# The depthwise convolution tap by tap on VectorE, the rotary rotation as a partition shuffle, and a new order of the work

**Profile.** The page is one execution under the profiler, slowest core; times in us unless marked ns, Lnnn a source line. Parts: engine busy times, 40 slices in busy tenths (PEclk is TensorE's granted clock), DMA queues, the critical chain, the costliest instruction groups (busy, mean ns, idle before and its releaser), DMA issues.

```text
span 2272.5 us, 59994 instructions; the slowest of 8 cores (2261.3 to 2272.5 us)
## 1 busy us (share of the span) xinstructions
PE 2070.0 (91%) x21400; PEld 1223.3 (54%) x21400; DVE 1192.6 (52%) x2130; ACT 1613.5 (71%) x1953; POOL 609.1 (27%) x618
## 2 busy tenths in 40 slices
PE   4668999999999999999999899999998999999996
PEld 1335555555556555655565455655564555654553
DVE  0464456574557554556557545764485455623232
ACT  2242789579985988688877888688975898564552
POOL 1212233232232232222233222332142213313222
...
GB/s 255 224 160 73 30 50 25 76 66 18 27 55 62 40 32 27 66 48 28 27 58 75 20 32 37 71 50 23 13 71 71 13 23 46 75 199 129 128 110 57
DMA packets 103555, 152.84 MB, mean 67 GB/s; under 512 B 39268, under 2 KB 76260, under 8 KB 103014
## 3 DMA queue, kind: packets, MB, share of 16 engines
...
...
## 4 chain that ended last, share of the span: by engine, by line
PE 75%; issue 6%; ACT 6%; DVE 6%; DMA 3%; POOL 1%; DVEq 0%; POOLq 0%; SPq 0%; ACTq 0%
PE ps_f L965 37%; PE ps_av L965 24%; PE ps_s L965 14%; ACT Et L1187 3%; DMA wa<-w_ada 2%; DMA xt<-xs 1%; ACT L1187 1%; DVE avs L1436 1%; DVE I L1532 1%; DVE att_b L1476 1%; ACT M L1187 1%; ACT A L1187 1%; PE ps_f L1101 0%; DVE rt L1383 0%; DVE rden L1449 0%
## 5 line engine op out<-in xcount | busy, mean ns | idle before, releaser
L1187 ACT ACTIVATE Et<-ps_s 128x1024 bf16<-128x1024 f32 x1168 | 1144.2, 1031 | 483.8 <-PE ps_s L965 477.8
L965 PE MATMUL ps_av<-vh,Et 128*128 128x129 bf16 x9216 | 727.4, 222 | 19.7 <-DVE avs L1436 17.9
L965 PEld LDWEIGHTS ps_av<-vh,Et 128*128 128x128 bf16 x9216 | 530.5, 98 | 265.0 <-issue 259.5
L965 PE MATMUL ps_s<-qT,kT 64*128 64x256 bf16 x4608 | 454.0, 275 | 58.6 <-ACT Et L1187 44.6
L965 PEld LDWEIGHTS ps_s<-qT,kT 64*128 64x128 bf16 x4608 | 136.2, 94 | 283.8 <-issue 209.8
L897 POOL TENSOR_TENSOR M<-A 128x512 f32<-128x512 f32 x112 | 127.6, 1139 | 363.8 <-ACT A L1187 359.7
L965 PE MATMUL ps_f<-hT,wq 128*128 128x512 bf16 x896 | 217.0, 387 | 6.0 <-DVEq L669 4.1
L965 PE MATMUL ps_f<-wq,hT 128*128 128x128 bf16 (+1 forms) x2304 | 158.6, 227 | 3.2 <-DVE vp L1415 1.8
L965 PEld LDWEIGHTS ps_f<-wq,hT 128*128 128x128 bf16 x2304 | 144.5, 99 | 15.5 <-issue 8.1
L863 POOL TENSOR_TENSOR kT<-rt,rt 128x512 bf16<-128x512 f32 x64 | 88.1, 1377 | 229.3 <-DVE rt L1388 213.2
L965 PE MATMUL ps_f<-wO,mt 128*128 128x512 bf16 x600 | 138.8, 384 | 0.5 <-DVE yt L1581 0.5
(11 more groups left out here) (151 smaller groups left out, 2530.3 us busy)
## 6 DMA issues: line engine op xcount, KB each, us to landing
...
wa<-w_ada POOLq DMA_DIRECT2D x8, 1536.0 KB, 11.0
...
```

What stands on the lines that cost most here:

```text
L965: return e.matmul(out, lhsT=lhsT, rhs=rhs, start=start, stop=stop, skip_group_check=skip)
L1187: return e.activation(out=out, in_=in_, func=func, scale=scale, bias=bias)
```

**Starting point.**

- time, median of 3 runs: 2272.7 us (2271.69 to 2273.05)
- profiled execution, its own time: 2274.06 us
- its span, slowest core (all: 2261.3 to 2272.5): 2272.5 us
- mean granted TensorE clock of the 8 cores: 0.977 to 0.979
- TensorE busy: 2070.0 us, 91%
- ScalarE busy: 1613.5 us, 71%; 83 table loads, 106.5 us
- VectorE busy: 1192.6 us, 52%
- GpSimd busy: 609.1 us, 27%
- VectorE, cast `qb` of the rotation (L1381), x96: 66.0 us, 688 ns each
- VectorE, cosine product (L1383), x96: 65.4 us, 681 ns each
- VectorE, sine product (L1388), x96: 65.8 us, 685 ns each
- VectorE, eviction of the convolution with its bias (L1518), x72: 53.8 us, 747 ns each
- VectorE, diagonal taps `wD` (L1493), x40: 12.6 us
- GpSimd, product of two 128x512 f32 (L897), x112: 127.6 us, 1139 ns each
- GpSimd, rotation's sum into `kT` (L863), x64: 88.1 us, 1377 ns each

**Reference program.**

```python
h = rms_norm(x, g_pre) * (1.0 + scale) + shift
q, k, v, g_att, x_lru, g_lru = split(h @ w_in)
q, k = axial_rope(q), axial_rope(k)            # latents only
o = softmax(q1 k1') v - lam * softmax(q2 k2') v   # 8 heads, 512 cached keys + 4096 latents
att = rms_norm(o, g_subln) * (1 - lam_init) * silu(g_att)

def rot(x, pos):                               # in axial_rope, halves of 16 channels
    return concatenate([x1 * cos - x2 * sin, x1 * sin + x2 * cos])

def centred_conv(x, w, b):                     # x_lru, per channel, along the tokens
    y = b
    for j in range(CONV_WIDTH):
        y = y + xp[:, j:j + T] * w[j]

r, i = sigmoid(u @ w_r + b_r), sigmoid(u @ w_i + b_i)   # u = centred_conv(x_lru), both directions
log_a = -8 * r * softplus(-lru_lam)
h_t = exp(log_a) * h_(t-1) + sqrt(-expm1(2 log_a)) * i * u
out = concatenate([att, (h_forward + h_backward) * silu(g_lru)]) @ w_out
y = x + gate * rms_norm(out, g_post)
```

**Patch.** The C, KS and QS fills and their matrices are gone from TensorE. VectorE makes each convolution chunk with five operations, a product with tap and bias and four fused multiply-adds that read the input `xl` shifted by one token each; the order has them as Ca (two taps), Cb (two) and Cc (one). For the rotation VectorE swaps groups of 16 partitions with `stream_shuffle` from PSUM into `rt2` and multiplies with the cosine into `rt1`; GpSimd multiplies `rt2` with the sine and adds. The written orders of all engines are new; two places of two of them are shown.

```diff
+TAPS = [2, 0, 1, 3, 4]
...
 PE_ORDER = """
...
-566 CK4.0b; 568 I4.5b K4.0a; 570 KS4.0b V4.0a; 571 K4.1b; 572 V4.1a KS4.1b; 574 K4.2a; 575 C4.0b KS4.2a; 578 V4.2b K4.3a; 579 G4.0b KS4.3a;
...
+566 I4.4b; 567 K4.0a R4.5b; 569 V4.0a I4.5b; 570 K4.1a; 572 V4.1b K4.2a; 574 G4.0b; 575 V4.2a; 576 K4.3b; 578 V4.3a K4.4b;
...
 DVE_ORDER = """
...
-530 finish3.6 PT4.1; 532 gated4.0; 537 X4.3; 538 gated4.1; 539 C4.4; 542 gated4.2; 543 X4.2; 545 C4.3 X4.1 scan4.0; 547 X4.0;
...
+500 scan3.11; 502 Cc4.5 gated3.12 lru_out3.1; 503 X4.1; 507 LG3.2; 508 lru_out3.2; 510 gated3.13 Ca4.4 X4.0; 511 Cb4.4;
+512 avs3.5 Cc4.4 Q4.1; 514 finish3.5; 515 LG3.3; 516 squares3.2; 517 scan3.12; 519 apply3.2; 521 scan3.13; 522 MT3.2 prompt_states3.0;
...
+        def conv_ops(j, c):
+            return 5 * (9 * j + C_ORDER.index(c) + 1)
...
             def load_table(r):
                 if r >= 2:
-                    kind, h, n = ROPES[r - 2]
-                    read_out(e, SWAP[kind], h, n)
+                    e.wait_ge(s_p_rope, r - 1)
...
             def rope_add(kind, h, g):
-                r = RIDX[SWAP[kind], h, g]
+                r = RIDX[kind, h, g]
                 read_out(e, kind, h, g)
+                e.wait_ge(s_d_tab[r % 2], 16 * (r // 2 + 1))
+                e.tensor_tensor(rt2, rt2, tab[r % 2][:, 1, :], ALU.mult).then_inc(s_p_sin, 1)
                 if h > 0:
-                    if kind == "KS":
+                    if kind == "K":
                         e.wait_ge(s_pe_S, NU * (h - 1) + 2 + 18 * 7 + 3 + 2 * g + 1)
                     else:
                         e.wait_ge(s_pe_S, NU * (h - 1) + 2 + 18 * (2 * g + 2))
-                dst = qT[:, g * 512:(g + 1) * 512] if kind == "QS" else kT[:, 512 + g * 512:512 + (g + 1) * 512]
+                dst = qT[:, g * 512:(g + 1) * 512] if kind == "Q" else kT[:, 512 + g * 512:512 + (g + 1) * 512]
+                e.wait_ge(s_p_sin, r + 1)
                 e.tensor_tensor(dst, rt1, rt2, ALU.add).then_inc(s_p_rope, 1)
...
             def chunk_bf16(j, c):
-                read_out(e, "C", j, c)
...
-            def rope_swap(k, kind, h, g):
-                read_out(e, SWAP[kind], h, g)
-                mm(fbank(k), pmat, qb, True, True).then_inc(s_pe_fill, 1)
...
-            def lru_conv(k, j, c):
-                read_out(e, "X", j, 8 if c == 8 else max(c - 1, 0))
-                e.wait_ge(s_v_wD, j + 1)
-                if c < 8:
-                    for tp in range(5):
-                        x = mm(fbank(k), wD[:, tp, :], xl[:, c * 512 + tp:c * 512 + tp + 512], tp == 0, tp == 4)
-                else:
-                    for s in range(2):
-                        for tp in range(5):
-                            x = mm(fbank(k)[:, s * 256:(s + 1) * 256], wD[:, tp, :], xl[:, 4100 + s * 260 + tp:4100 + s * 260 + tp + 256],
-                                   tp == 0 and s == 0, tp == 4, True)
                 x.then_inc(s_pe_fill, 1)
...
             def rope_first(kind, h, g):
+
                 k, r = FIDX[kind, h, g], RIDX[kind, h, g]
                 written(e, kind, h, g)
                 if r > 0:
-                    pk, ph, pg = ROPES[r - 1]
-                    written(e, SWAP[pk], ph, pg)
                     e.wait_ge(s_p_rope, r)
-                e.tensor_copy(qb, fbank(k))
+                e.stream_shuffle(rt2, fbank(k), [i ^ 16 for i in range(32)])
                 e.wait_ge(s_d_tab[r % 2], 16 * (r // 2 + 1))
                 e.tensor_tensor(rt1, fbank(k), tab[r % 2][:, 0, :], ALU.mult).then_inc(s_evac[FBANK[k]], 1)
-
-            def rope_second(kind, h, g):
-                k, r = FIDX[kind, h, g], RIDX[SWAP[kind], h, g]
-                written(e, kind, h, g)
-                e.tensor_tensor(rt2, fbank(k), tab[r % 2][:, 1, :], ALU.mult).then_inc(s_evac[FBANK[k]], 1)
...
-            def taps(j):
-                if j > 0:
-                    written(e, "C", j - 1, 8)
-                for tp in range(5):
-                    x = e.tensor_scalar(wD[:, tp, :], ident, lvec[:, j, tp:tp + 1], None, ALU.mult)
-                x.then_inc(s_v_wD, 1)
...
             def take_x(j, c):
                 k = FIDX["X", j, c]
                 written(e, "X", j, c)
                 if j > 0:
-                    written(e, "C", j - 1, 8 if c == 8 else 0)
+                    e.wait_ge(s_v_uf, conv_ops(j - 1, 8 if c == 8 else 0))
...
-            def take_conv(j, c):
-                k = FIDX["C", j, c]
-                written(e, "C", j, c)
+            def conv_taps(j, c, taps):
+
                 if c == 8:
-                    e.wait_ge(s_v_iu, NDC * j + PIECE[0, 0] + 1)
-                elif c < 4:
-                    e.wait_ge(s_v_iu, NDC * j + PIECE[c + 4, 1] + 1)
-                elif j > 0:
-                    e.wait_ge(s_v_iu, NDC * (j - 1) + (13 if c == 4 else PIECE[c - 4, 0]) + 1)
-                e.tensor_scalar(uf[uslot(c)], fbank(k), lvec[:, j, 5:6], None, ALU.add).then_inc(s_evac[FBANK[k]], 1)
+                    shifted = lambda tp: xl[:, 4100:4620].rearrange("p (a b) -> p a b", a=2)[:, :, tp:tp + 256]
+                    u = uf[uslot(c)].rearrange("p (a b) -> p a b", a=2)
+                else:
+                    shifted = lambda tp: xl[:, c * 512 + tp:c * 512 + tp + 512]
+                    u = uf[uslot(c)]
+                for tp in taps:
+                    if tp == 2:
+                        read_out(e, "X", j, 8 if c == 8 else max(c - 1, 0))
+                        if c == 8:
+                            e.wait_ge(s_v_iu, NDC * j + PIECE[0, 0] + 1)
+                        elif c < 4:
+                            e.wait_ge(s_v_iu, NDC * j + PIECE[c + 4, 1] + 1)
+                        elif j > 0:
+                            e.wait_ge(s_v_iu, NDC * (j - 1) + (13 if c == 4 else PIECE[c - 4, 0]) + 1)
+                        e.tensor_scalar(u, shifted(tp), lvec[:, j, tp:tp + 1], lvec[:, j, 5:6], ALU.mult, ALU.add).then_inc(s_v_uf, 1)
+                    else:
+                        e.wait_ge(s_v_uf, conv_ops(j, c) - 5 + TAPS.index(tp))
+                        e.scalar_tensor_tensor(u, shifted(tp), lvec[:, j, tp:tp + 1], u, ALU.mult, ALU.add).then_inc(s_v_uf, 1)
```

More of the change, by code:

```diff
@@ L63 @@
[L63 to L70, removed]
@@ new lines @@
+196 G1.2b; 199 R1.6a X2.7b I1.6a; 202 X2.6b R1.7a; 204 I1.7b; 207 X2.5a R1.8b; 210 I1.8a; 216 X2.4b; 218 R1.9a; 220 Q2.1b I1.9a; 222 R1.10a;
+225 I1.10b X2.3a; 226 R1.11a; 229 MT1.2b I1.11a; 232 X2.2b G1.3a; 239 LG1.1b; 244 R1.12a; 247 I1.12b X2.1a; 248 LG1.2a; 251 R1.13b;
+254 I1.13a X2.0b; 255 LG1.3b; 257 Q2.2a; 259 G1.4a; 262 MT1.3b; 263 R2.0a; 266 LG1.4b; 269 I2.0a; 273 CK2.0b; 274 K2.0a;
+277 R2.1b V2.0a K2.1b; 278 I2.1a; 280 V2.1b R2.2a; 281 K2.2b I2.2a; 284 V2.2b K2.3a; 285 G2.0b; 286 V2.3a; 287 K2.4a; 289 V2.4b K2.5a;
@@ new lines @@
+391 I3.0b; 395 LG2.3a; 398 R3.1b; 401 LG2.4a; 404 Q3.2b; 406 I3.1a; 408 MT2.3b; 409 R3.2b X3.8a; 410 I3.2b; 414 G2.4a; 419 CK3.0b; 421 K3.0a;
+423 V3.0b K3.1a; 426 R3.3b V3.1a K3.2b; 427 I3.3a; 429 V3.2b R3.4a; 430 K3.3b I3.4a; 433 G3.0b V3.3a; 434 K3.4b; 435 V3.4a K3.5b; 437 R3.5a;
+438 V3.5b I3.5a; 439 K3.6b; 441 V3.6a MT2.4b; 443 K3.7a; 444 V3.7b; 448 R3.6a; 451 Q3.3b MT3.0a; 454 I3.6b; 457 X4.7a G3.1b;
+460 R3.7a X4.6b I3.7a; 463 R3.8b PK4.0a; 464 I3.8b; 467 PQ4.0a; 468 LG3.0b; 470 PT4.0a; 473 R3.9a; 476 X4.5b I3.9a; 478 R3.10b;
@@ new lines @@
+4 X0.7 K0.2 apply0.0; 5 V0.2 K0.3; 7 MT0.0 X0.6 Ca0.7; 8 V0.3 Cb0.7 K0.4 Cc0.7; 9 V0.4; 10 K0.5; 11 V0.5 X0.5 Ca0.6; 12 K0.6 Cb0.6;
+13 V0.6 Cc0.6; 14 K0.7; 15 V0.7; 18 gate0.1; 19 X0.4 Ca0.5; 20 avs0.2 Cb0.5; 21 Q0.1; 23 Cc0.5; 24 gated0.0 finish0.2; 25 X0.3 Ca0.4;
+27 gated0.1; 28 Cb0.4 Cc0.4; 29 X0.2; 30 Ca0.3 gated0.2 Cb0.3; 32 X0.1 Cc0.3 Ca0.2 Q0.2; 33 X0.0; 34 Cb0.2; 36 scan0.0; 38 avs0.3 Cc0.2;
+39 finish0.3; 41 Ca0.1; 42 squares0.1; 43 Cb0.1; 44 X0.8; 45 Cc0.1; 46 gated0.3 apply0.1; 48 Ca0.0; 50 MT0.1 Cb0.0 scan0.1; 52 Cc0.0;
@@ new lines @@
+53 gate0.2 scan0.2; 54 Q0.3; 56 avs0.4 finish0.4; 59 gated0.4; 64 Q1.0 gated0.5 PK1.0; 65 PQ1.0; 66 scan0.3; 67 scan0.4; 69 LG0.0 scan0.5;
+70 PT1.0; 73 avs0.5; 74 gated0.6; 75 PT1.1; 76 finish0.5 squares0.2; 78 Q1.1; 79 gated0.7; 80 apply0.2; 82 X1.7; 83 gated0.8 MT0.2;
+84 Ca0.8 Cb0.8; 86 Cc0.8; 87 scan0.6; 88 X1.6 gate0.3 scan0.7; 90 X1.5 scan0.8; 92 avs0.6 finish0.6; 94 X1.4 lru_out0.0; 96 gated0.9;
+97 X1.3; 101 gated0.10; 105 X1.2 gated0.11 Ca1.7; 107 Cb1.7; 108 Cc1.7 Ca1.6 scan0.9; 110 avs0.7 LG0.1 Cb1.6; 112 finish0.7;
@@ new lines @@
+113 Cc1.6 squares0.3; 115 Q1.2; 116 Ca1.5 gated0.12; 117 Cb1.5; 119 apply0.3 gate0.4 Cc1.5; 120 X1.1; 121 MT0.3 scan0.10;
+124 lru_out0.1 scan0.11; 127 LG0.2 avs0.8; 128 CK1.0 finish0.8; 129 lru_out0.2; 130 K1.0; 131 gated0.13 Ca1.4 Cb1.4; 132 V1.0;
+133 Cc1.4 scan0.12; 134 LG0.3; 135 K1.1 scan0.13 V1.1 prompt_states0.0; 136 K1.2; 137 lru_out0.3 V1.2; 138 LG0.4 K1.3 lru_out0.4;
+140 gate1.0 V1.3; 141 K1.4; 143 V1.4; 144 K1.5; 146 avs0.9 finish0.9 V1.5 gated1.0 K1.6; 147 avs1.0 Ca1.3; 148 avs1.1 Cb1.3;
@@ new lines @@
```

(82 more changed lines are left out.)

413 lines of the change are left out of this document (155 added, 258 removed).

**Predicted.** TensorE was taken to bound the kernel, with ScalarE the next limit. 99 us of matmuls taken off it, less about 16 us for exposed exponentials and late evictions, gave a gain of 83 us: 2190 us, range 2150 to 2235.

**After the run.** Faster: a run takes 0.51% less time than it did.

| | before | after |
|---|---|---|
| time, median | 2273.2 us | 2262.4 us |
| ratio of the times, 95% interval | | 0.9949 (0.9938 to 0.9959) |
| spans of the 8 cores | 2261.3 to 2272.5 us | 2242.0 to 2265.3 us |
| mean granted TensorE clock by core | 0.977 to 0.979 | 0.958 to 0.969 |
| TensorE busy, slowest core | 2070.0 us | 2000.3 us |

What follows compares the result with a forecast made beforehand.

Steps and rivals of the forecast that it cites:

- The sign: Whole kernel: faster by over 0.2% at a chance of 0.93, within 0.2% at 0.02, slower by over 0.2% at 0.05.
- The work taken off TensorE: Convolution and rotation matmuls on TensorE: 416 full ones worth 90 us and 80 half-wide ones 9, together 99 us.
- I take off about 16 us: Deduction from the 99 us: a shorter TensorE queue exposes ScalarE's exponentials, and a fuller VectorE queue evicts accumulators later.
- Neither engine is full: VectorE, at some 61% of a shorter span, and GpSimd, near a third, were both said to have room.
- VectorE's sum, 1340 us: VectorE's work: 280 us of convolution operations added, eviction, taps and sine product removed, net +148 us, from 1193 to about 1340.
- GpSimd's product: GpSimd gains 96 sine products at 1.139 us, 109 us, and stays near a third; nothing was deducted for them.
- the rotation's longer chain: Rotation on VectorE and GpSimd: its new chain of 3.9 us fits between K fills two or more steps of about 1.9 us apart.
- The clock: TensorE's granted clock: given as 1.00 in two typical stretches of 142 us; no term for a change of it.
- The strongest way to the other side: VectorE's in-order convolutions delay 80 accumulator copies and 112 gate pieces by 0.7 us each: 134 us, ending near 2300; slower 0.05.

**Why the prediction was wrong in size, and what the runs put in its place.**

The forecast was 2190 us, with a range of 2150 to 2235; measured were 2262.4 us, a ratio of 0.9949 (0.9938 to 0.9959). The sign was right, the size a seventh of the forecast.

**Main cause.** TensorE did lose matmuls worth some 99 us, but it then waited for VectorE and ScalarE, and after such waits it ran at a lower clock. Its waits for VectorE grew from 70.2 to 109.9 us and those for ScalarE from 59.9 to 100.3. Behind the first stands the work that the change put on GpSimd and VectorE. With GpSimd's 96 sine products left out, the kernel after gains 42 us (ratio 0.9763), the largest single step; with three of the five convolution operations a chunk left out on VectorE it gains 28 us (0.9825). A third share is ScalarE's, whose work the change did not touch: with a tanh in place of its square roots, and so 80 table loads gone, the kernel after gains 29 us (0.9823) and the kernel before nothing (1.0001). Taps and table loads together give 76 us, more than their sum, so the shares are not terms to be added; each hides part of another.

**The work taken off TensorE: right, as far as the runs show.** 496 matmuls at 0.216 us and at half that were put at 99 us. TensorE's busy time fell from 2070.0 to 2000.3 us; 2070.0 - 99 = 1971, and the other 29 us are by this estimate the same matmuls at a lower clock. Against 70 us less of busy time stand 62.5 us more idle (265.0 against 202.5), and 70 - 62.5 leaves the 7 us by which the slowest core's span fell. With the three taps and the table loads gone, the change is worth 88 us against the kernel before without the table loads.

**"I take off about 16 us" for exposed ScalarE and late evictions: the term that was mis-sized.** Both mechanisms were named, and were most of the result. TensorE's waits for exponentials went from 44.6 to 83.9 us, those for the `avs` copies, which free the attention accumulators, from 20.4 to 39.7, those for `att_b`, the gated attention output, from 11.1 to 24.2. The step assumed that work taken off the busiest engine comes back unless the next one is full. It is not so here: with four of five convolution matmuls left out of the kernel before and nothing added anywhere, 62 us less on TensorE gave 22 us (0.9904), and the wait for exponentials grew from 44.6 to 63.3 us. The matmuls had been the cover under which ScalarE did its bursts.

**"Neither engine is full", said of VectorE and GpSimd: the step that failed.** VectorE's mean load, 62% where 61% were forecast, says nothing of where in its queue an `avs` copy stands when TensorE needs it. At 449 to 456 us of the slowest core's trace two such copies stand behind a rotation and two convolution operations, and TensorE is idle 2.66 and 2.49 us. The convolution alone, in one block of five operations and in the old order, made the kernel 72 us slower (1.0319). That the new order, with the block split, is why the whole change did not lose is likely, but no run separates the two.

**VectorE's sum, 1340 us: 76 us too small.** It took durations from a kernel in which GpSimd did less; without the sine products the sum comes to 1359.1 us, so that 57 of the 76 are theirs. The five convolution operations cost 307.6 us, not 280, and operations that the change leaves alone got longer, `att_b` from 426 to 569 ns and the scaling of `avs` from 311 to 403.

**GpSimd's product was priced at nothing: wrong.** GpSimd did stay near a third, at 33%, but the product took 1389 ns and not 1139, and it costs by its load, not by its place: moved behind the rotation's sum, where nothing reads it, it left the time at 2262.7 us. And the rotation's part of the change alone, in the old order, made the kernel 8 us slower (1.0035) though it takes some 21 us off TensorE and 61 us off VectorE. That the rotation's longer chain would fit between the K fills was right: VectorE's shuffles waited for GpSimd's sum 6.3 us in all.

**The clock: not in the sum.** The cores had a granted clock of 0.977 to 0.979 before and have 0.958 to 0.969 after. The 29 us are an estimate for the slowest core, whose clock is the lowest; on the six cores with all matmuls in their records the busy time fell by 78 us on average, which leaves 21 by the same sum. The clock followed the stalls: at 449 to 456 us it was 1.00 until the second of TensorE's two waits and 0.50 behind it, and eight matmuls took 0.62 us before that wait and 1.02 us after it.

**The strongest way to the other side** was that VectorE's order would hold up the accumulator copies and the scan's inputs for 134 us, and the time end at 2300 us. That mechanism came, at a smaller price: TensorE's waits for VectorE grew by 40 us.

Three things are open. How much of GpSimd's 42 us is VectorE's longer operations and how much GpSimd's own queue, where `rs_j`, a small result that `att_b` needs, stands behind the product, was not separated by a run. The traces speak for the first: without the products VectorE is busy 57 us less and waits for GpSimd 10 us less (60.9 to 51.2), and TensorE's waits for GpSimd itself were only 1.5 us. No run took the clock's share alone. And no run had the whole change in the old order.
